# A two-layer transformer step on one core: first stage without its barrier, page table handled by GpSimd, residual fetched back in two transfers

## The edit

In the first stage the barrier is gone, and the semaphores of this stage are no longer among those that the barriers clear. Each engine waits for what it needs: SyncE for the copies and sums and for GpSimd's tables before it stores XT, TensorE for the constants before its sum of squares and for the tables before the projection. The thirteen transfers of the page table and the arithmetic on them are GpSimd's, and so are three casts of constants; the bulk of the constants is loaded after the first two GLU weights instead of before them. At the end of the mixers, blocks 0 and 1 of x_s are fetched after the second transpose of LATE tiles, the other six after the last, with a semaphore of their own that VectorE waits for at block 2.

```diff
+        MADE = KVC[:, 0:64]
...
-        names("col_inv col_mean col_rstd row_mean row_rstd row_in0 row_in1 row_in2 row_in3 row_in4 row_in5 row_T row_ev row_odd row_out")
+        names("col_inv col_mean col_rstd row_mean row_rstd row_odd")
...
@@ sync
-            sp.dma_start(const[:, P:], A["consts"][:, P:]).then_inc(const_in, 16)
-
-            def tables_in():
-                flat = A["page_table"].rearrange("b j -> (b j)")
-                sp.dma_start(pages, flat.unsqueeze(0)).then_inc(loaded_once, 16)
-                for r in range(4):
-                    sp.dma_start(piece_rows[r:P:4, 0:4], flat.rearrange("(g n) -> n g", g=4)).then_inc(loaded_once, 16)
-                for r in range(P // NPG):
-                    sp.dma_start(block_rows[r:P:P // NPG, :], A["page_table"].rearrange("b j -> j b")).then_inc(loaded_once, 16)
-
...
             norm_in(first)
             gates_in(0, first)
-            tables_in()
+            sp.dma_start(const[:, P:], A["consts"][:, P:]).then_inc(const_in, 16)
             gates_in(1, first)
...
-            sp.wait_ge(S["row_ev"], QT + 1)
-            arrive(sp, "sp")
+            sp.wait_ge(row_ev, QT + 1)
+            sp.wait_ge(row_sq, QT + 1)
+            sp.wait_ge(row_sum, QT + 2)
+            sp.wait_ge(tables_made, TABLES_MADE)
             for n in range(KD):
                 store_residual(n)
...
                 out_block(3, 1)
+                sp.wait_ge(S["oa_T"], 2)
+                sp.dma_start(XT[:, 0:2, :].rearrange("p k n -> p (k n)"), x_s[:, 0:2 * ROWS]).then_inc(S["x_in"], 16)
                 sp.wait_ge(S["oa_T"], len(LATE))
-                sp.dma_start(XT.rearrange("p k n -> p (k n)"), x_s).then_inc(S["x_in"], 16)
+                sp.dma_start(XT[:, 2:KD, :].rearrange("p k n -> p (k n)"), x_s[:, 2 * ROWS:]).then_inc(S["wo_in"], 16)
...
@@ tensor
-            pe.wait_ge(const_in, 16)
-            arrive(pe, "pe")
...
                                 if k == KD // 2:
+                                    pe.wait_ge(const_in, 16)
                                     pe.wait_ge(S["sq_added"], 1)
                                     sum_squares(SQA)
...
                 pe.wait_ge(S["w_tok"], 80)
+                pe.wait_ge(tables_made, TABLES_MADE)
...
@@ scalar
-            arrive(act, "act")
+            act.wait_ge(row_ev, QT + 1)
...
@@ vector
-            dve.wait_ge(const_in, 16)
-            V.tensor_copy(identb, ident)
-            V.tensor_copy(cnegb, C("cneg"))
-            V.tensor_copy(wnegb, C("wneg"))
-            page_rows()
-            arrive(dve, "dve")
+            dve.wait_ge(row_ev, QT + 1)
+            dve.wait_ge(row_sum, QT + 2)
...
                 dve.wait_ge(S["wm_in"], 1040)
+                dve.wait_ge(const_in, 16)
...
                 for n in range(KD):
+                    if n == 2:
+                        dve.wait_ge(S["wo_in"], 48)
                     residual(n, n % 2, 0)
...
@@ gpsimd
+            flat = A["page_table"].rearrange("b j -> (b j)")
+            G.dma_start(pages, flat.unsqueeze(0)).then_inc(loaded_once, 16)
+            for r in range(4):
+                G.dma_start(piece_rows[r:P:4, 0:4], flat.rearrange("(g n) -> n g", g=4)).then_inc(loaded_once, 16)
+            for r in range(P // NPG):
+                G.dma_start(block_rows[r:P:P // NPG, :], A["page_table"].rearrange("b j -> j b")).then_inc(loaded_once, 16)
...
             pool.wait_ge(loaded_once, 208)
-            everyone()
+            G.tensor_copy(rows, block_rows).then_inc(tables_made, 1)
+            G.tensor_copy(quads, piece_rows[:, 0:4]).then_inc(tables_made, 1)
+            pool.wait_ge(const_in, 16)
+            pool.wait_ge(tables_made, 2)
+            G.tensor_scalar(rows, rows, float(P // NPG), C("sixteenth"), ALU.mult, ALU.add).then_inc(tables_made, 1)
+            G.tensor_scalar(quads, quads, 16.0, C("quarter"), ALU.mult, ALU.add).then_inc(tables_made, 1)
+            pool.wait_ge(tables_made, 4)
+            G.tensor_copy(block_rows, rows)
+            for n in range(4):
+                last = G.tensor_scalar(pieces.rearrange("p (g n) -> p g n", g=4)[:, :, n], quads, float(n), None, ALU.add)
+            last.then_inc(tables_made, 1)
+            pool.wait_ge(tables_made, 5)
+            G.tensor_copy(piece_rows, pieces).then_inc(tables_made, 1)
+            G.tensor_copy(identb, ident).then_inc(tables_made, 1)
+            G.tensor_copy(cnegb, C("cneg")).then_inc(tables_made, 1)
+            G.tensor_copy(wnegb, C("wneg")).then_inc(tables_made, 1)
+            pool.wait_ge(tables_made, TABLES_MADE)
```

More of the change, by code:

```diff
@@ L434, in build_step @@
         const_in = sem("const_in")
+        row_in = [sem(f"row_in{n}") for n in range(6)]
+        row_T, row_ev = sem("row_T"), sem("row_ev")
+        row_sq, row_sum = sem("row_sq"), sem("row_sum")
+        tables_made = sem("tables_made")
         names("act_done dve_done")
-        names("col_inv col_mean col_rstd row_mean row_rstd row_in0 row_in1 row_in2 row_in3 row_in4 row_in5 row_T row_ev row_odd row_out")
+        names("col_inv col_mean col_rstd row_mean row_rstd row_odd")
         names("sq_ready sq_added sq_summed xn_ready xt_free w_tok gains glu_mm glu_ev glu_in glu_sig glu_done")
@@ L578, in build_step, with load_of @@
         ROW_LOADS = ((0,), (1,), (2, 3), (4, 5), (6, 7), (QT,))
+        def load_of(t):
+            return next(n for n, tiles in enumerate(ROW_LOADS) if t in tiles)
+        TABLES_MADE = 9
         def each_tile(step):
@@ L589, in _ @@
                 if a < QT:
-                    sp.dma_start(XSA[:, a:b, :], A["x_prompt"][0, a * P:b * P, :].rearrange("(t p) n -> p t n", p=P)).then_inc(S[f"row_in{n}"], 16)
+                    sp.dma_start(XSA[:, a:b, :], A["x_prompt"][0, a * P:b * P, :].rearrange("(t p) n -> p t n", p=P)).then_inc(row_in[n], 16)
                 else:
-                    sp.dma_start(XS[QT][0:NS, :], A["x_sample"].rearrange("b t d -> (b t) d")).then_inc(S[f"row_in{n}"], 16)
-            sp.dma_start(const[:, P:], A["consts"][:, P:]).then_inc(const_in, 16)
-            def tables_in():
-                flat = A["page_table"].rearrange("b j -> (b j)")
-                sp.dma_start(pages, flat.unsqueeze(0)).then_inc(loaded_once, 16)
-                for r in range(4):
-                    sp.dma_start(piece_rows[r:P:4, 0:4], flat.rearrange("(g n) -> n g", g=4)).then_inc(loaded_once, 16)
-                for r in range(P // NPG):
-                    sp.dma_start(block_rows[r:P:P // NPG, :], A["page_table"].rearrange("b j -> j b")).then_inc(loaded_once, 16)
+                    sp.dma_start(XS[QT][0:NS, :], A["x_sample"].rearrange("b t d -> (b t) d")).then_inc(row_in[n], 16)
             def gates_in(f, layer):
@@ L876, in _ @@
                 dst = O["y_prompt"][0, t * P:(t + 1) * P, :] if t < QT else O["y_sample"].rearrange("b t d -> (b t) d")
-                sp.wait_ge(S["row_ev"], t + 1)
+                sp.wait_ge(row_ev, QT + 1 + t + 1)
                 sp.wait_ge(S["row_odd"], t + 1)
-                sp.dma_start(dst, XS[t][0:P if t < QT else NS, :]).then_inc(S["row_out"], 16)
+                sp.dma_start(dst, XS[t][0:P if t < QT else NS, :]).then_inc(x_out, 16)
             for f in range(2):
@@ L882, in _ @@
             sp.wait_ge(g1_in, 16 * (layers + 1))
-            sp.wait_ge(x_out, 128 * (layers + 1))
-            sp.wait_ge(S["row_out"], 16 * (QT + 1))
+            sp.wait_ge(x_out, 128 * (layers + 1) + 16 * (QT + 1))
         @block.tensor
@@ L897, in _ @@
                 r = rows_of(t)
-                pe.wait_ge(S[f"row_in{next(n for n, tiles in enumerate(ROW_LOADS) if t in tiles)}"], 16)
+                pe.wait_ge(row_in[load_of(t)], 16)
                 if t >= 4:
-                    pe.wait_ge(S["row_ev"], t - 3)
+                    pe.wait_ge(row_ev, t - 3)
                 for j in range(KD):
@@ L903, in _ @@
                     last = tr(PS[:, at:at + r], XS[t][0:r, j * P:(j + 1) * P], ident[0:r, 0:r])
-                last.then_inc(S["row_T"], 1)
-            pe.wait_ge(const_in, 16)
-            arrive(pe, "pe")
+                last.then_inc(row_T, 1)
             def sum_squares(src):
@@ L1440, in _ @@
                 if t >= 4:
-                    pe.wait_ge(S["row_ev"], t - 3)
+                    pe.wait_ge(row_ev, QT + 1 + t - 3)
                     pe.wait_ge(S["row_odd"], t - 3)
@@ L1460, in _ @@
                 r = rows_of(t)
-                act.wait_ge(S[f"row_in{next(n for n, tiles in enumerate(ROW_LOADS) if t in tiles)}"], 16)
+                act.wait_ge(row_in[load_of(t)], 16)
                 if t:
-                    act.wait_ge(S["sq_ready"], t)
-                run(SQT[0:r], XS[t][0:r, 0:DM - P], ACT.Square, accum_out=RSUM[0:r, t:t + 1]).then_inc(S["sq_ready"], 1)
+                    act.wait_ge(row_sq, t)
+                run(SQT[0:r], XS[t][0:r, 0:DM - P], ACT.Square, accum_out=RSUM[0:r, t:t + 1]).then_inc(row_sq, 1)
             def square(n, total, parts, added):
@@ L1800, in _ @@
```

(33 more changed lines are left out.)

## The computation

```python
def merge_and_ffn(x, outs, p):
    o = jnp.concatenate([rmsnorm(o_i.reshape(B, T, GROUP_WIDTH), p['gnorm_g'][i])
                         for i, o_i in enumerate(outs)], axis=-1)
    h = x + o @ p['w_out']
    u = jax.nn.relu(rmsnorm(h, p['norm2_g']) @ p['w_ff1'])
    return h + jnp.square(u) @ p['w_ff2']

def layer_sample(x, p, ...):
    xn = rmsnorm(x, p['norm1_g'])
    qa, ka, va, logf, glu, qc, kvc, gc, ud, vd = project(xn, pos, p)
    ...
# reference(): the caches are read through the page table, in each layer l
        past_k = cache_fox_kv[l, page_table, :, 0].reshape(DB, P, N_HEADS_A, HEAD_DIM)
        past_logf = cache_fox_logf[l, page_table].reshape(DB, P, N_HEADS_A)
        past_nsa = cache_nsa_kv[l, page_table].reshape(DB, P, 4, HEAD_DIM)
```

## The kernel as it stood

| | |
|---|---|
| time, median of 3 runs | 3500.89 us (3498.96 to 3500.92) |
| the profiled execution: its time, its span | 3503.42 us, 3501.3 us |
| busy: TensorE, VectorE, ScalarE, GpSimd | 3299.0 us (94%), 1454.7 (42%), 1013.3 (29%), 219.8 (6%) |
| mean granted TensorE clock | 0.977 |
| HBM | 264.34 MB read, 50.46 MB written |

### Its profile

One profiled execution on the slowest core, in us unless ns is written; L12 is line 12 of the kernel. 1 busy time (PEld: TensorE's weight loads), 2 busy tenths in 40 slices (PEclk: granted clock), 3 DMA queues, 4 the chain that ended last, 5 costly groups with the idle time before them and its releaser, 6 DMA issues.

```text
span 3501.3 us, 55937 instructions
## 1 busy us (share of the span) xinstructions
PE 3299.0 (94%) x22642; PEld 1894.1 (54%) x22642; DVE 1454.7 (42%) x2792; ACT 1013.3 (29%) x1804; POOL 219.8 (6%) x146
## 2 busy tenths in 40 slices
PE   7999988888899999999999998888888999999998
PEld 4555566666644444444445555666665444444444
DVE  5965643333544311332169556433335533113322
ACT  2123334443533310231112233444443322002211
POOL 0211100000200000000011111000011000000000
PEclk9999999999999999999999998999998999999999
DMA  8423424323221211113153225233313112111322
GB/s 261 119 89 104 130 75 146 122 89 100 76 80 48 66 49 30 48 54 92 50 161 108 86 88 178 81 110 118 127 58 105 43 47 66 48 30 48 78 74 88
DMA packets 376981, 312.52 MB, mean 89 GB/s; under 512 B 122845, under 2 KB 359930, under 8 KB 369658
## 3 DMA queue, kind: packets, MB, share of 16 engines
q1 hardware_dynamic: 369354, 208.60, 21.2%
q0 software_dynamic: 7424, 101.19, 7.7%
HBM read 264.34 MB, written 50.46 MB: 90 GB/s over the span
## 4 chain that ended last, share of the span: by engine, by line
PE 88%; DVE 4%; ACT 3%; issue 2%; DMA 1%; SPq 1%; POOLq 0%; DVEq 0%; ACTq 0%
PE PS L921 44%; PE PS L1038 13%; PE PS L1306 5%; PE PS L1329 5%; PE PS L952 4%; PE PS L1197 3%; PE PS L1013 2%; PE PS L1348 1%; ACT arena L1607 1%; PE PS L1243 1%; PE PS L1204 1%; DVE arena L2200 1%; PE PS L1088 1%; PE PS L999 1%; PE PS L1209 1%
## 5 line engine op out<-in xcount | busy, mean ns | idle before, releaser
L921 PE MATMUL PS<-arena 128*128 128x512 bf16 (+1 forms) x10080 | 1553.9, 318 | 9.9 <-DVE arena L1888 9.9
L921 PEld LDWEIGHTS PS<-arena 128*128 128x128 bf16 x10080 | 754.8, 98 | 808.5 <-issue 16.5
L1038 PE MATMUL PS<-arena 128*128 128x512 f32 (+3 forms) x1152 | 477.6, 570 | 0.0
L1483 ACT ACTIVATE arena<-arena 128x1024 bf16<-128x1024 f32 (+1 forms) x108 | 141.4, 1309 | 1091.6 <-PE PS L921 1080.4
L1038 PEld LDWEIGHTS PS<-arena 128*128 128x128 f32 (+1 forms) x1152 | 208.3, 184 | 236.6 <-issue 203.6
L2514 DVE TENSOR_TENSOR arena<-PS,arena 128x1088 f32<-128x1088 f32 (+1 forms) x48 | 62.0, 1292 | 658.4 <-PE PS L921 634.8
L2205 DVE TENSOR_REDUCE arena<-PS 128x1 f32<-128x1024 f32 (+5 forms) x192 | 138.8, 724 | 379.9 <-PE PS L1309 379.3
L1306 PE MATMUL PS<-arena 128*128 128x512 f32 (+3 forms) x576 | 237.5, 520 | 7.7 <-ACT arena L1616 7.7
L2538 DVE SCALAR_TENSOR_TENSOR arena<-PS,arena 128x1088 f32<-128x1088 f32 x64 | 82.7, 1292 | 354.7 <-PE PS L921 354.2
L1329 PE MATMUL PS<-arena 128*128 128x64 f32 x1632 | 222.3, 284 | 0.0
L1329 PEld LDWEIGHTS PS<-arena 128*128 128x128 f32 x1632 | 210.9, 203 | 5.2 <-DVE arena L2416 1.7
(11 more groups left out here) (352 smaller groups left out, 2864.1 us busy)
## 6 DMA issues: line engine op xcount, KB each, us to landing
arena<-in_w_ff SPq DMA_DIRECT2D x64, 512.0 KB, 4.2
arena<-in_w_ff SPq DMA_DIRECT2D x32, 1024.0 KB, 5.7
arena<-in_cache_nsa_kv SPq DMA_DIRECT2D x256, 64.0 KB
x_s<-arena SPq DMA_DIRECT2D x24, 544.0 KB, 3.5
arena<-x_s SPq DMA_DIRECT2D x2, 4352.0 KB, 13.0
arena<-in_w_in SPq DMA_DIRECT2D x4, 2048.0 KB, 14.7
arena<-in_w_out SPq DMA_DIRECT2D x16, 512.0 KB, 4.2
arena<-in_w_in SPq DMA_DIRECT2D x12, 512.0 KB, 5.8
```

Source lines behind the costliest of these rows:

```text
L921: last = mm(PS[:, 1536 * k + a:1536 * k + a + wd], ww[:, c, :], xx[:, c, a:a + wd], start=c == 0 and n == 0, stop=c == blocks - 1 and n == 2)
L1038: last = mm(PS[0:r, c * 512:c * 512 + b - a], XNT[:, j, t * P:t * P + r], Wt[:, j, a:b], start=j == 0, stop=j == KD - 1)
L1483: run(WH[k][:, 0:blocks, :], src[k][:, 0:blocks, :], ACT.Copy).then_inc(S["w_hi"], 1)
```

## Forecast, written ahead of the run

TensorE was taken to bound the kernel almost throughout, except at the residual's return and the first stage. Gains of 14.8 and 6 us made 21 us off 3500.9, so 3480 us, range 3473 to 3489.

## On the chip

The edit hardly moved the run time (-0.35%).

The change makes the kernel faster: 3489.66 us (median of 8 runs, 3482.74 to 3492.0) against 3499.78 us (8 runs, 3494.69 to 3502.83), a ratio of 0.9965 with a 95% interval of 0.9955 to 0.9976. The two medians differ by 10.1 us; the ratio on the 3500.9 us of before gives 12 us, and its interval 8 to 16. The profiled execution took 3490.78 us, its span is 3489.0 us, 12.3 less than before. The forecast was 21 us less, 3480 us; the ratio on 3500.9 us gives 3488.6 us, at the slow end of its range of 3473 to 3489, and the median itself lies 0.7 us beyond it.

A forecast was written before the change was run, and what follows sets the result against it.

The forecast's parts named there:

- The residual: Return of x_s in both layers: fetching two blocks earlier removes 9.8 us of TensorE idle plus slow clock, 14.8 us.
- The first stage: Kernel start up to the mixing weights: SyncE starts 4.5 us sooner, TensorE gives 1.7 more, together 6 us gained.
- this date of the tables: First stage: GpSimd's page tables ready near 29 us, so SyncE, which waits for them, starts 4.5 us sooner.
- the landing of the page table: First stage: GpSimd's 13 transfers, put at 1.5 us each to issue, land near 24 us.
- The forecast's 4 to 5 us: First stage: estimated time of GpSimd's eleven small operations on the tables after the landing near 24 us.
- The other side that was named: First stage: four-byte transfers crawl, tables ready about 60 us, SyncE's chain 26 us late, time about 3511; slower given 0.01.

## Afterwards

### Why the prediction was right in one part and wrong in the other

**The residual: right.** The step said that fetching the first two residual blocks a quarter of the bytes ahead removes 4.9 us of idle of TensorE in each layer, and the slow clock behind it, 14.8 us in all. With this part alone the kernel took 3484.1 us against 3498.7, 14.6 us less. In the trace of the changed kernel the 4.9 us gaps became 0.05 us, and in the first layer the granted clock in the five microseconds behind was 1.00 instead of 0.50, of the two levels 2.4 instead of 1.2 GHz. One size in this step was off: the first fetch left 8.3 us ahead of the second and not 12. It landed at 958.7 us, still well before block 0's product ended at 968.3, so that nothing hung on it.

**The first stage: wrong in sign.** The step said that SyncE's chain of stores and small loads, not TensorE, sets the end of this stage, so that only SyncE's start counts; that held, as moving SyncE's first store moved the whole stage. It then put the tables at 29 us and SyncE 4.5 us sooner, for a gain of 6 us in all. The step that failed is this date of the tables: they were ready at 36.2 us and SyncE's first store came 2.7 us later than before, 36.24 against 33.56. With the new first stage alone the kernel took 3504.7 us against 3498.7, a ratio of 1.0015 (1.0004 to 1.0027). A term of 6 us of gain was thus a loss of 5 to 6; that the total still came near the stated range is owed to the residual's part and to the width of the range.

**The main cause of the outcome.** The change gains 10 to 12 us and not 21, since of the 14.6 us that the residual's part brings alone, 5 to 6 are paid back in the first stage, where SyncE waits for GpSimd's tables before it stores x. With that wait moved behind SyncE's loads, and nothing else changed, the first store stood at 26.55 us and the kernel took 3483.0 us against 3489.7 (the 95% intervals of the two ratios, 0.9932 to 0.9966 and 0.9955 to 0.9976, overlap).

**Why the tables were late.** The forecast took the landing of the page table as the last input, near 24 us. It landed at 17.6, sooner than forecast; the last input was the constants, which the diff had moved behind the gate weights and which the sum left out. Three things had a part:

1. GpSimd's thirteen transfers of four-byte elements hold the bulk loads down to 200 GB/s from 7.2 to 13.5 us. With these transfers held back until the rows had landed, the loads ran at 415 GB/s and the constants were issued at 16.9 us instead of 21.7. What this is worth in time was not shown: the transfers then started too late, the tables were ready at 36.0 us and the kernel took 3491.9 us. The Trainium skill, DMA: Bandwidth & Descriptors, Queues, rings and completion order, says that each DMA engine takes turns between the queues that have work for it, a packet at a time. Turns alone don't account for this trace: the packets of GpSimd's queue took 3.0% of the engines' time from 7.2 to 13.5 us, and all packets 55% against 102% without these transfers, so that the engines stood idle for almost half of it. What they waited for is open.
2. The constants were issued at 21.66 us and landed at 30.32, behind gate weights whose issue alone held SyncE's queue for 16.4 us.
3. GpSimd's arithmetic took 5.8 us from the constants on, its first operations next to VectorE's gain products. With the constants landed at 27.3 us it took 7.8 us, so that their earlier arrival gained nothing (3487.9 us); with VectorE waiting meanwhile it took 2.6 us and the kernel 3481.0 us. The forecast's 4 to 5 us lies between the two and rested on no row of the trace. The Trainium skill, GPSIMD Engine Reference, Key points, has GpSimd share its SBUF interfaces with VectorE, contended when VectorE's instruction runs in a mode that uses two ports or has two SBUF inputs. This case agrees: the slow operations stand beside VectorE's scalings and its addition in SBUF, and a twin cast takes 2.06 us there and 0.29 behind them. That the scalings ran in a two-port mode is not shown by any run.

**A cost that the forecast did not have.** The late release left TensorE idle for 4.91 us in front of the projection, and the clock behind it was 0.57 for five microseconds (1.00 before). TensorE arrived 1.8 us sooner than before, and VectorE's sum that it needs there ended 4.7 us later. The projection's first 32 products took 15.99 us instead of 13.79. So 3.1 us of delay at the start of the projection became 5.3 us behind it. A forecast of an earlier release should have had this cost too: in the kernel whose first store stood at 26.55 us TensorE still arrived ahead of VectorE and waited 2.20 us there, and the clock behind was 0.66.

**The other side that was named** was that GpSimd's small transfers crawl and the tables come only at about 60 us. They came late, but at 36.2 us, and the page table was not what they waited for last: it had landed at 17.6 us.

**What stays open.** 2.1 us of the first stage's 5.3 us came back before the output projection's transposes in the profiled executions. Both have dips of the granted clock in the attention part, at different places; whether this is by chance or follows from the shift was not tried. How the small transfers leave the DMA engines idle is open as well.

### What to carry to other kernels

Before pricing a shortened first stage, find the wait that ends last in it and list every input of that wait: here the moved load of the constants was in the diff, fed the new tables, and was missing from the sum. Small arithmetic on a chain is costly on GpSimd while VectorE works in SBUF (7.8 us here against 2.6), and tiny transfers on a second queue can halve the rate of the loads that everything waits for (200 against 415 GB/s here). Where an engine starts sooner but what it needs later does not, price the wait and the slow clock behind it. A piece of a transfer that is needed first can be fetched as soon as its own memory is free, and such a fetch is worth the idle it removes plus the slow clock behind that idle.

### What the runs showed of the hardware

- Casts of 128 by 128 elements on GpSimd took 0.29 us with VectorE idle and 2.06 us beside VectorE's SBUF operations; a scaling of 128 by 4 took 0.27 us against 0.83 and 2.50. In the full change the 2.50 us operation ended at 34.14, with VectorE's last operation at 34.08. A scaling of VectorE's out of PSUM from 34.08 us on, in the kernel with the page table's transfers held back, did not slow GpSimd's casts beside it (0.20 and 0.29 us).
- Thirteen transfers of 512 bytes in four-byte elements cost GpSimd 0.53 to 0.76 us each to issue in the full change and took 7 to 9 us more to land beside the bulk loads, and the bulk rate was 200 GB/s beside them from 7.2 to 13.5 us against 415 without them, with the DMA engines busy 55% of the time against 102% (the share is a sum over packets and can pass 100%).
- An idle of only 2.20 us of TensorE, in the kernel that stored x before the tables, was followed by a granted clock of 0.66 for five microseconds; in the kernel in which VectorE waits for the tables TensorE had no idle there, and the clock stayed at 1.00 in the same stretch.
